# One layer on 8 cores: the adaLN weight loaded by contraction rows, the other half's x transposed unmodulated and modulated in place, own x normalised and transposed inside the next stage

### What is the reference?

```
mod_x = jnp.split(jax.nn.silu(c) @ w_ada + b_ada, 6, axis=-1)
mod_c = jnp.split(jax.nn.silu(c_ctx)[None] @ w_ada + b_ada, 6, axis=-1)
...
qr, kr, vr, gr, cq, ckv, kpe = split_projection(modulate(x, mod_x[0], mod_x[1]) @ w_in)
qr_c, kr_c, vr_c, gr_c, cq_c, ckv_c, kpe_c = split_projection(modulate(ctx, mod_c[0], mod_c[1]) @ w_in)
```

### What was edited?

`w_ada` is now loaded in 16 transfers. Transfer kc is 128 contraction rows with all 4096 columns needed (one contiguous run of 16 KB in f32 per row, where a run was 2 KB), through four buffers of 8 KB per partition. PE adds its 32 matmuls of 2 columns into one bank, `ps0`, that stays open over all 16 transfers; the shift and scale are known only after the last. The number of matmuls (512) and bytes is the same.

The `oth` and `ctx` tiles are normalised as before, but mean and variance come from `bn_stats` on DVE alone, so ACT's squares are gone. They are transposed between the modulation's parts (after transfers 1, 3 and 5), copied to `xm_oth` and `xm_ctx` without modulation, and modulated there in place, SBUF to SBUF, once `modsT` is known: three parts of 16 operations, 12 on DVE and 4 on ACT. Stage B starts after the first part. Its first weights `wkB0` and `wvB0` lie in the space of `xm_own`, and their transfers stand in POOL's queue between transfers 7 and 8 of `w_ada`. The tables of the decay (LG, MT, XiF, WF and so on), which stood ahead of the first x tile on ACT and DVE, now stand behind the copies of `oth` and `ctx`.

The 8 own tiles are loaded after the modulation and go through two `xt` buffers and a pair buffer `xno` during stage B. Each pair is transposed by 32 operations into four banks, at four places: after the first half's states, after K tile 5, after V tile 1 and after V tile 7 of the second half. ACT alone takes them out, by 16 operations of 128x256 a pair.

```
+OWN_AFTER = {"start": 0, ("k", 5): 1, ("v", 1): 2, ("v", 7): 3}
...
-    wada = [tile("wada%d" % i, 175 + 16 * i, [16, 512]) for i in range(2)]
-    wkB = [tile("wkB0", 175, [16, 512]), tile("wkB1", 113, [16, 512])]
-    wvB = tile("wvB", 191, [16, 512])
+    wada = [tile("wada%d" % i, 175 + 8 * i, [4096]) for i in range(4)]
+    xno = tile("xno", 165, [2, 2048])
+    wkB = [tile("wkB0", 41, [16, 512]), tile("wkB1", 175, [16, 512])]
+    wvB = [tile("wvB0", 57, [16, 512]), tile("wvB1", 191, [16, 512])]
...
+            def load_ada(kc):
+                s = "d_wada%d" % (kc % 4)
+                if kc >= 4:
+                    e.wait_ge(S["pe"], at("pe", "m1", kc - 4))
+                e.dma_start(out=wada[kc % 4][:, :], in_=bass.AP(w_ada, kc * 128 * 6 * D, [[6 * D, 128], [1, 2 * D]])).then_inc(S[s], up(s, "m1", kc, by=16))
+
+            for kc in range(8):
+                load_ada(kc)
             e.dma_start(out=wkB[0][:, :, :], in_=w_in_cols(1024, 512)).then_inc(S["d_wk0"], up("d_wk0", "B", by=16))
-            e.wait_ge(S["pe"], at("pe", "m1", 7))
-            e.dma_start(out=wvB[:, :, :], in_=w_in_cols(2048, 512)).then_inc(S["d_wv"], up("d_wv", "B", 0, by=16))
-            e.wait_ge(S["act"], at("act", "xn", 17))
+            e.dma_start(out=wvB[0][:, :, :], in_=w_in_cols(2048, 512)).then_inc(S["d_wv0"], up("d_wv0", "B", by=16))
+            for kc in range(8, 16):
+                load_ada(kc)
+            e.wait_ge(S["pe"], at("pe", "m1", 15))
             e.dma_start(out=wkB[1][:, :, :], in_=w_in_cols(1536, 512)).then_inc(S["d_wk1"], up("d_wk1", "B", by=16))
-            e.wait_ge(S["pe"], at("pe", "Bk", 0, 9))
+            e.dma_start(out=wvB[1][:, :, :], in_=w_in_cols(2560, 512)).then_inc(S["d_wv1"], up("d_wv1", "B", by=16))
+            e.wait_ge(S["pe"], at("pe", "Bk", 1, 9))
...
-            for i, (blk, src, t, j) in enumerate(A_TILES):
+            source = {"oth": x_oth, "ctx": ctx_in}
+            for i, (blk, src, t, j) in enumerate(A_TILES[:10]):
...
+            e.wait_ge(S["pe"], at("pe", "m1", 15))
+            e.wait_ge(S["act"], at("act", "xn", 9))
+            for t in range(8):
+                if t >= 2:
+                    e.wait_ge(S["act"], at("act", "xno", t - 2))
+                s = "d_xo%d" % (t % 2)
+                e.dma_start(out=xt[t % 2][:, :], in_=x_own.ap()[t * 128:(t + 1) * 128, :]).then_inc(S[s], up(s, "xo", t, by=16))
+            e.wait_ge(S["act"], at("act", "xno", 7))
...
-            for i in range(8):
-                e.wait_ge(S["d_wada%d" % (i % 2)], at("d_wada%d" % (i % 2), "m1", i))
-                if i >= 2:
-                    e.wait_ge(S["dve"], at("dve", "m1", i - 2))
-                for cc in range(4):
-                    for kc in range(16):
-                        m = e.matmul(ps[i % 2][:, cc * 2:cc * 2 + 2], lhsT=wada[i % 2][:, kc, cc * 128:(cc + 1) * 128], rhs=sTb[:, kc, :], start=(kc == 0), stop=(kc == 15))
-                m.then_inc(S["pe"], up("pe", "m1", i))
...
+            e.matmul(ps[0][:, 0:64], lhsT=JUNK[:, 0:128], rhs=JUNK[:, 0:64], start=True, stop=False)
+
+            def modulation(kc):
+                s = "d_wada%d" % (kc % 4)
+                e.wait_ge(S[s], at(s, "m1", kc))
+                for cb in range(32):
+                    m = e.matmul(ps[0][:, 2 * cb:2 * cb + 2], lhsT=wada[kc % 4][:, cb * 128:(cb + 1) * 128], rhs=sTb[:, kc, :], start=False, stop=(kc == 15 and cb == 31))
+                m.then_inc(S["pe"], up("pe", "m1", kc))
+
+            def x_transposes(blk):
+                src, t0, nt = A_BLOCKS[blk]
...
+            for kc in range(16):
+                modulation(kc)
+                if kc in (1, 3, 5):
+                    x_transposes((kc - 1) // 2)
...
+            def own_transposes(pair):
+                e.wait_ge(S["act"], at("act", "xno", 2 * pair + 1))
+                for c in range(4):
+                    b = free_bank_b(b_order.index(("own", pair, c)))
...
+            for t in range(10):
+                if t in (0, 4, 8):
+                    e.wait_ge(S["act"], at("act", "mod", t // 4, 15))
+                    e.wait_ge(S["dve"], at("dve", "mod", t // 4, 14))
+                b_tile(0, t, "k")
+                b_tile(0, t, "v")
             b_states(0)
-            e.wait_ge(S["d_wk1"], at("d_wk1", "B"))
             e.wait_ge(S["dve"], at("dve", "Bs", 0, 1))
-            for t in range(10):
-                b_tile(1, t, "k", 20 + t)
-            e.wait_ge(S["d_wv"], at("d_wv", "B", 1))
-            for t in range(10):
-                b_tile(1, t, "v", 30 + t)
+            own_transposes(0)
+            for what in "kv":
+                s = "d_w%s1" % what
+                e.wait_ge(S[s], at(s, "B"))
+                for t in range(10):
+                    b_tile(1, t, what)
+                    if (what, t) in OWN_AFTER:
+                        own_transposes(OWN_AFTER[(what, t)])
...
+            for i in range(6):
+                normalised(i)
+            x_out(0)
+            for i in range(6, 10):
+                normalised(i)
+            x_out(1)
...
+            for part, (src, c0, n, jm) in enumerate((("oth", 0, 512, 0), ("oth", 512, 512, 0), ("ctx", 0, 256, 4))):
+                for kc in range(3, 16, 4):
...
+                    x = xm[src][:, kc, c0:c0 + n]
+                    a(e.activation(out=x, in_=x, func=AF.Identity, scale=modsT[:, jm + 1, kc:kc + 1], bias=modsT[:, jm, kc:kc + 1]), "mod", part, kc)
...
+            def normalised_own(t):
+                e.wait_ge(S["dve"], at("dve", "ovar", t))
+                a(e.activation(out=STT[:, 10 + t, 3:4], in_=STT[:, 10 + t, 1:2], func=AF.Sqrt, bias=EPSC[:, 0:1]), "osd_", t)
+                e.wait_ge(S["dve"], at("dve", "onmr", t))
+                if t >= 2:
...
+            def own_out(pair):
+                for c in range(4):
+                    b = b_order.index(("own", pair, c)) % 8
+                    e.wait_ge(S["pe"], at("pe", "xmo", pair, c))
+                    for k in range(4):
+                        kc = c * 4 + k
+                        a(e.activation(out=xm["own"][:, kc, pair * 256:(pair + 1) * 256], in_=psb[b][:, k * 256:(k + 1) * 256], func=AF.Identity,
+                                       scale=modsT[:, 1, kc:kc + 1], bias=modsT[:, 0, kc:kc + 1]), *(("xmo", pair, c) if k == 3 else ("xmox", pair, c, k)))
...
+            for t in range(10):
+                values_out(0, t)
+                if t in (5, 8):
+                    normalised_own((t - 5) // 3)
+            own_out(0)
+            normalised_own(2)
+            normalised_own(3)
+            for t in range(10):
+                if ("k", t) in OWN_AFTER:
+                    own_out(1)
+                    normalised_own(4)
+                    normalised_own(5)
+            for t in range(10):
+                values_out(1, t)
+                if ("v", t) in OWN_AFTER:
+                    own_out(OWN_AFTER[("v", t)])
+                    if OWN_AFTER[("v", t)] == 2:
+                        normalised_own(6)
+                        normalised_own(7)
...
+            def moments(i):
+                e.wait_ge(S["d_xt%d" % (i % 3)], at("d_xt%d" % (i % 3), "xt", i))
+                norm_stats(i, xt[i % 3], "", i)
...
+            moments(0)
+            for i in range(6):
+                shifts(i)
+                moments(i + 1)
+            x_out(0)
+            for i in range(6, 10):
+                shifts(i)
+                if i < 9:
+                    moments(i + 1)
+            x_out(1)
...
-            def sums(i):
-                e.wait_ge(S["d_xt%d" % (i % 3)], at("d_xt%d" % (i % 3), "xt", i))
-                v(e.tensor_reduce(out=STT[:, i, 0:1], in_=xt[i % 3][:, :], axis=AX.X, op=ALU.add), "sum", i)
...
+            for part, (src, c0, n, jm) in enumerate((("oth", 0, 512, 0), ("oth", 512, 512, 0), ("ctx", 0, 256, 4))):
+                if part == 0:
+                    e.wait_ge(S["act"], at("act", "xmT", 2, 14))
...
+                    if kc % 4 != 3:
+                        x = xm[src][:, kc, c0:c0 + n]
+                        v(e.tensor_scalar(out=x, in0=x, scalar1=modsT[:, jm + 1, kc:kc + 1], scalar2=modsT[:, jm, kc:kc + 1], op0=ALU.mult, op1=ALU.add), "mod", part, kc)
...
+            for t in range(10):
+                keys_out(0, t)
+                if t in (4, 7):
+                    own_moments((t - 4) // 3)
+                elif t in (5, 8):
+                    own_shifts((t - 5) // 3)
+            states_out(0)
+            for t in (2, 3):
+                own_moments(t)
+                own_shifts(t)
+            for t in range(10):
+                keys_out(1, t)
+                if ("k", t) in OWN_AFTER:
+                    for t2 in (4, 5):
+                        own_moments(t2)
+                        own_shifts(t2)
+            for t in (6, 7):
+                own_moments(t)
+                own_shifts(t)
+            states_out(1)
```

(31 more changed lines are left out.)

194 lines of the change are left out of this document (80 added, 114 removed).

### What does the profiler show before the change?

The page is one execution under the profiler, slowest core; times in us unless marked ns, Lnnn a source line. Parts: engine busy times, 40 slices in busy tenths (PEclk is TensorE's granted clock), DMA queues, the critical chain, the costliest instruction groups (busy, mean ns, idle before and its releaser), DMA issues.

```text
span 3037.0 us, 31381 instructions; the slowest of 8 cores (2957.1 to 3037.0 us)
## 1 busy us (share of the span) xinstructions
PE 1772.1 (58%) x9867; PEld 850.6 (28%) x9867; DVE 1181.8 (39%) x2489; ACT 718.8 (24%) x1504; POOL 519.7 (17%) x602
## 2 busy tenths in 40 slices
PE   0126998385585888898725445665555565565620
PEld 0123454132232444443322112222222222222200
DVE  2055513544543676676753112222122222222227
ACT  3064022221212454450241001111011111111113
POOL 0000000312313100000003202222222222222100
PEclk9967998696796999999857767777777777777765
DMA  9963350412403898724667999999999999999975
GB/s 165 175 154 82 46 84 8 56 19 38 56 11 53 130 130 119 114 42 115 122 152 137 177 178 163 175 173 174 173 174 177 174 171 176 172 184 189 181 217 215
DMA packets 178208, 398.58 MB, mean 131 GB/s; under 512 B 43392, under 2 KB 146304, under 8 KB 157312
## 3 DMA queue, kind: packets, MB, share of 16 engines
q0 software_dynamic: 162736, 337.55, 67.0%
q1 hardware_dynamic: 15312, 59.02, 5.7%
HBM read 850.76 MB, written 61.87 MB: 300 GB/s over the span
## 4 chain that ended last, share of the span: by engine, by line
PE 41%; DMA 28%; DVE 11%; issue 7%; another core or an unknown queue 7%; ACT 4%; POOL 1%; DVEq 0%; ACTq 0%; POOLq 0%; SPq 0%
PE ps L634 14%; DMA ring<-ew_up 11%; DMA ring<-ew_gate 11%; PE ps L1010 5%; PE ps L1025 4%; DMA wada<-w_ada 4%; PE ps L1004 4%; PE ps L943 3%; DVE rec L1550 2%; PE ps L894 2%; PE ps L909 2%; PE ps L895 2%; PE ps L854 1%; DMA yy<-y2d 1%
## 5 line engine op out<-in xcount | busy, mean ns | idle before, releaser
L1025 PE MATMUL ps<-ring,hidT 128*128 128x512 bf16 x752 | 243.1, 495 | 232.1 <-DMA ring<-ew_down 194.9
L1010 PE MATMUL ps<-ring,xgT 128*128 128x512 bf16 x752 | 237.1, 485 | 213.0 <-DMA ring<-ew_up 197.2
L1776 DVE TENSOR_TENSOR hid<-ps,sgt 128x512 bf16<-128x512 f32 x47 | 32.5, 692 | 740.7 <-PE ps L1010 702.3
L1004 PE MATMUL ps<-ring,xgT 128*128 128x512 bf16 x752 | 208.5, 440 | 121.1 <-DMA ring<-ew_gate 109.0
L1227 ACT ACTIVATE xgT<-ps,modsT 128x128 bf16<-128x128 bf16 x376 | 136.2, 467 | 455.4 <-PE ps L995 455.4
L1787 DVE SCALAR_TENSOR_TENSOR yt<-ps,gsl,G 128x512 f32<-128x512 f32 x188 | 138.1, 749 | 254.7 <-PE ps L1025 251.7
L1181 ACT ACTIVATE pt<-ps 128x512 bf16<-128x512 f32 x288 | 164.9, 600 | 155.3 <-PE ps L895 132.6
L1235 ACT ACTIVATE sgt<-ps 128x512 f32<-128x512 f32 x47 | 28.1, 597 | 697.2 <-PE ps L1004 697.2
L1025 PEld LDWEIGHTS ps<-ring,hidT 128*128 128x128 bf16 x752 | 87.0, 121 | 373.2 <-issue 340.6
L1010 PEld LDWEIGHTS ps<-ring,xgT 128*128 128x128 bf16 x752 | 87.2, 119 | 360.5 <-issue 318.2
L1004 PEld LDWEIGHTS ps<-ring,xgT 128*128 128x128 bf16 x752 | 81.4, 110 | 243.4 <-issue 181.8
(11 more groups left out here) (367 smaller groups left out, 2918.8 us busy)
## 6 DMA issues: line engine op xcount, KB each, us to landing
ring<-ew_gate POOLq DMA_DIRECT2D x32, 2048.0 KB
ring<-ew_up POOLq DMA_DIRECT2D x32, 2048.0 KB
ring<-ew_down POOLq DMA_DIRECT2D x32, 2048.0 KB
wlate<-w_ada POOLq DMA_DIRECT2D x16, 2048.0 KB, 25.1
wada<-w_ada POOLq DMA_DIRECT2D x8, 2048.0 KB, 29.3
yy<-y2d SPq DMA_DIRECT2D x16, 1024.0 KB, 22.5
xt<-x_oth SPq DMA_DIRECT2D x8, 1024.0 KB, 13.2
xt<-x_own SPq DMA_DIRECT2D x8, 1024.0 KB, 5.3
```

What stands on the lines that cost most here:

```text
L1004: m = e.matmul(ps[2][:, :], lhsT=xgT[n % 2][:, kc, :], rhs=ring[r][:, kc, :], start=(kc == 0), stop=(kc == 15))
L1010: m = e.matmul(ps[3][:, :], lhsT=xgT[n % 2][:, kc, :], rhs=ring[r][:, kc, :], start=(kc == 0), stop=(kc == 15))
L1025: m = e.matmul(ps[5 + q % 3][:, :], lhsT=hidT[n % 2][:, fc, :], rhs=view(ring[r], fc * 2048 + nb_ * 512, [[1, 512]]), start=(fc == 0), sto ...
```

### How long did it take before?

| | |
|---|---|
| Time, median of 3 runs (lowest, highest) | 3038.4 us (3034.44, 3043.37) |
| Time of the profiled execution | 3038.56 us |
| Its span on core 4, the slowest | 3037.0 us |
| Spans of the 8 cores | 2957.1 to 3037.0 us |
| Busy share of the span: PE, DVE, ACT, POOL | 58%, 39%, 24%, 17% |

### Did it help?

Change in run time: -2.3%.

The changed kernel takes 2969.9 us (median of four executions, 2966.5 to 2972.0), the kernel before 3038.8 us beside it (3034.4 to 3043.4): a ratio of 0.9765, 95% interval 0.974 to 0.9789. The forecast was 2978 us. The profiled execution took 2969.32 us, with a span of 2967.8 us on core 0 and 2967.4 us on core 4.

A forecast was written before the change was run, and what follows sets the result against it. Bound: a serial relay over 18 tiles between modulation and stage B, then PE in stage B. -73.9 (start of B) + 2.4 (clock) + 10.8 (stage B) = -60.7 us from 3038.56 gave 2978 us, range 2958 to 3002.

The forecast's parts named there:

- Last landing at 190 us: Before stage B: 32.9 MB of queued transfers, queues kept full, last landing at 190 us (ends 180 and 213).
- The x chain: Before stage B: x tiles' work hidden under transfers, copies done near 100 us, tables by 120, with 70 us of cover.
- the x chain holds the modulation back: Rival, 8%: PE takes `w_ada` transfers only after block 0's transposes; 2984 us, or 2998 at 20 us of idle DMA.
- Stage B's start: Stage B starts 6 us after the last landing, at 196 instead of 269.9 us, a gain of 74 us.
- The clock: Start of stage B: PE at the lower clock level, first tile 6.02 us instead of 3.62, adding 2.4 us.
- Stage B's length: Stage B grows by 10.8 us, of which 8 to 10 are transposes; other bound 20 us.
- The stall: Second half of stage B, after V1: PE stalls about 2.2 us, as the third pair's last bank needs K7.
- Stage C: Stage C begins near 361 us, against 421.35 in the kernel before.
- the sum: Whole kernel: -73.9 (start of B) + 2.4 (clock) + 10.8 (stage B) = -60.7 us.
- from stage C on nothing is touched [...] I take the rest as a block that shifts: Stage C to the end: nothing goes by absolute time, so everything there only shifts.
- Run length and price per transfer: `w_ada` loads, two rivals: long runs are faster (12%, 2964 us); each transfer has its own price (8%, 2996 us).
- The experts' row: Experts' stage, 8 KB rows: 174 GB/s at share 0.99, against 155 at 1.12 for `w_ada`; by it, landing at 176 us.

The follow-up runs named there:

- quarter rows: Changed kernel with each `w_ada` transfer issued as four transfers of a quarter of its columns; ratio 0.9751 (0.9711 to 0.9791) to the kernel before.
- x first: Changed kernel with the third and all later `w_ada` transfers held until the third x tile landed; ratio 0.9742 (0.971 to 0.9774) to the kernel before.

### Why was the prediction right, and where it was not?

- **Last landing at 190 us:** the last matmuls stand at 191.0. This was luck in part, as two errors met: the first x tile landed at 58 us instead of 30, and the x chain behind it left 16 us of the engines empty; and the engines moved more per us than 172 GB/s where x was among the transfers (228 GB/s from 30 to 60 us). "The DMA share near 1.1 throughout" was wrong.
- **The x chain:** copies done at 127.5 us, not 100. Its tail and the tables were covered, as forecast, but its lateness held POOL. The prediction names this as a sign of being wrong: PE waits for ACT in the transposes of block 0 while no `w_ada` is in flight. It did, as no byte of `w_ada` moved from 58 to 93 us. This is the rival "the x chain holds the modulation back", at 8%: it does, by 7 to 9 us (quarter rows, x first). I had its condition right (landings longer than 25.6 us) and took the landings from a kernel with 2 KB runs.
- **Stage B's start:** 196 forecast, 198.0 measured. The multiplies took 0.38 us each and not 0.31, and the first part 5.3 us (192.7 to 198.0) instead of 3.7. The clock cost 5.49 - 3.62 = 1.9 us on the first K tile, not 2.4.
- **Stage B's length:** 151.4 us before, 167.3 after, of which 1.9 are the clock: +14.0, against 10.8. The stall stood where the queues had put it, at the last bank of the third pair, with 3.05 instead of 2.2 us. The other 2 to 3 us are the clock, which fell again behind this stall; the prediction had charged it only at the start of the stage.
- **Stage C:** 361 forecast, 365.3 measured. Up to here the sum was 4 us too hopeful; the time came out 8 us below the forecast. So the kernel gained 12 us behind stage C that the sum doesn't have, and that the total lies so near is luck.
- **The step that failed** is "from stage C on nothing is touched [...] I take the rest as a block that shifts". The change swaps the sum and squares for `bn_stats`, and with the last bits core 5 loads one expert less. Core 5 had been about as slow as core 4. What is measured beyond the shift is 13 us; the expert's part of it is 0 to 12 us by the figures above, and the rest stays open. Bytes that depend on data are no block that shifts.
- **Run length and price per transfer:** both are small here, 4% between 16 transfers with runs of 16 KB (169 GB/s) and 64 with runs of 4 KB (163). The Trainium skill ("DMA: Bandwidth & Descriptors", Specifications) has full rate from 512 B on; 163 and 169 GB/s agree with it to within these 4%. Whether runs of 2 KB are dearer stays open, as no version with them ran: the kernel before had 155 GB/s at a share of 1.12, beside 169 at 1.04. The experts' row, which the prediction set against it, it misread: those loads read runs of 32 KB or 8 KB, not 8 KB alone, and are cast like `w_ada`.

### What carries over to other kernels?

Where a stage waits for the last of many bytes, put under them whatever doesn't need them, in the order of need: here a transposition moved ahead of its modulation, and a weight needed one tile later behind one needed at once. A transfer of long rows on one queue can starve another queue that feeds the next hand-over, so look at each queue's share of the engines, not at their sum, and at what stands ahead in the starved queue. A stall of PE can cost twice its length, as the clock behind it shows. And compare the bytes of each core before and after: if they changed, the work changed.

### What did the hardware show unexpectedly?

Two queues with work on the same engines shared them by packets, about one for one, and so not by time. With `w_ada` in rows of 16 KB, the queue of x got 3.6% of the engines from 10 to 34 us; with rows of 4 KB 36.4%; in the kernel before, with 2 KB, 54.9% from 6 to 30 us. The first x tile landed at 58, 32 to 34 and 30 us. The engines were nearly full in all three.

A wait of 3.05 us in the midst of dense matmuls was followed by a granted clock of 0.57 over 8 us, and by 3 us of lost time beside the wait itself.
